# Token routing for a mixture of experts: rows scattered through DRAM in place of products with permutation matrices

## The chip, the cores and the metric

The kernel runs on one NeuronCore of a Trainium2 chip. The metric is the device time of one execution in microseconds; smaller is better.

## What is computed

A trunk of two layers over 512 tokens of width 1024, all float32. Each layer has three attention branches, gates, an output projection, and then a mixture of 32 experts, each token going to two of them:

```python
def hier_route(t, w_rg, b_rg, w_re, b_re):
    g_prob = jax.nn.softmax((t @ w_rg + b_rg).astype(F32), axis=-1)
    g_idx = jnp.argmax(g_prob, axis=-1)
    g_p = jnp.max(g_prob, axis=-1)
    e_logits = (t @ w_re + b_re).astype(F32).reshape(-1, N_GROUPS, EXPERTS_PER_GROUP)
    in_group = jnp.take_along_axis(e_logits, g_idx[:, None, None], axis=1)[:, 0]
    e_prob = jax.nn.softmax(in_group, axis=-1)
    top_p, top_i = lax.top_k(e_prob, TOP_K)
    top_p = top_p / jnp.sum(top_p, axis=-1, keepdims=True)
    weights = g_p[:, None] * top_p
    experts = (g_idx[:, None] * EXPERTS_PER_GROUP + top_i).astype(jnp.int32)
    return experts, weights
...
    # moe_forward: rows sorted by expert; for each expert e and its rows xb
        hid = jax.nn.silu(xb @ w_gate[e]) * (xb @ w_up[e])
        return hid @ w_down[e]
    # times the weight, summed per token
```

## The kernel before, in words

Every engine runs a program of its own; semaphores order them. `v(...)` and `own(...)` on VectorE are an operation with a wait for its own end. PE is TensorE, DVE VectorE, ACT ScalarE, POOL GpSimd; SP issues most DMAs, in the order in which its program lists them.

**The routing of a layer.** TensorE computes the router logits (L859). VectorE finds group and experts per token as one-hot tiles `sel1` and `sel2` (L1618 to L1642). TensorE turns the selections into ranks: products of `cand` with a strict upper triangle and with ones give each token its rank within its expert, and each expert its count (L866, L869: 14 products, two records each). ScalarE writes the normalised rows, features reordered, as `xnH` (L1203); VectorE writes what the rounding of the fast float type loses as `xnL` (L1656). VectorE makes `cnt`, `start` and the position of each of the 1024 (token, expert) rows in sorted order, `destf` (L1663 to L1670). From it, for each quarter q of 256 positions, it makes one-hot matrices `pick` (L1676, L1679); TensorE multiplies `xnH` and `xnL` by them (L881, 64 products per quarter), and ScalarE takes the result times the gain into `hsT`, the sorted rows with features on the partitions (L1217). Between the quarters VectorE orders the experts by count (L1686 to L1707, with one product of TensorE, L886): experts 0 and 1 are put first so that their weights can be loaded ahead, the rest follow by count. Then it works out the rows of the output buffer `ybuf` in DRAM (L1711 to L1728).

**The expert phase.** 32 experts in that order, in a first body of eight (L936) and a loop over three more. An expert takes one or two windows of 64 sorted rows; the first two have two each. For each window VectorE copies 64 columns of `hsT` into `xw` (L1734), TensorE runs gate and up (L893, L894), ScalarE the silu (L1226), VectorE the product (L1737), TensorE the turn (L901) and down (L907, L908), and ScalarE evicts (L1249) and issues the stores into `ybuf` (L1252). TensorE's order is: input products of expert p, then turn and down of expert p - 1. VectorE's order is: windows of p, hidden products of p; between the windows and the hidden products of the first expert it works out the tables of overflow windows (L1757 to L1793).

**The weights.** Six buffers of 2 MB hold three tensors each of two experts. SP loads experts 0 and 1 ahead (L542), waits for the order (L555), and from then on issues gate and up of expert p when the input products of p - 2 are done (`gu_done`) and down of p - 1 when the down products of p - 3 are done (L551).

**After the experts** POOL gathers two rows of `ybuf` per token with eight indirect DMAs of 128 rows (L598), and VectorE adds them to the residual (L1470).

Of the kernel before, what the change touches and what calls it, by code (L numbers as in the profile page):

```python
# [30 lines left out]
P = 128  # L31
D = 1024
# [19 lines left out]
NQ = SLOTS // QW  # L52
# [78 lines left out]
def arrived_at(l, j, p):  # L131

    return 64 * j + 16 * (16 * l + p // 2 + 1)

# [42 lines left out]
def _build(nc, ctx, a, out):  # L177
# [97 lines left out]
    xnH = at("xnH", [P, TT, D], 52, F32R)  # L275
    xnL = at("xnL", [P, TT, D], 0, F32R)
    pick = at("pick", [P, 2, TT, QW], 68, F32R)
# [31 lines left out]
    selp = tuple(bank[0][:, 160 + 128 * i:288 + 128 * i].rearrange("p (t e) -> p t e", t=TT) for i in range(2))  # L309
    picked = bank[3][:, 0:TT * NE].rearrange("p (t e) -> p t e", t=TT)  # L310
# [54 lines left out]
    xn_high = sem("xn_high")  # L365
    split_ready = sem("split_ready")
    pick_ready = sem("pick_ready")
    perm_done = sem("perm_done")
    perm_out = sem("perm_out")
# [91 lines left out]
    def _(sp):  # L461
# [67 lines left out]
        for l in range(DEPTH):  # L529
# [59 lines left out]
    def _(pool):  # L589
# [3 lines left out]
        for l in range(DEPTH):  # L593
            pool.wait_ge(tab_ready, l + 1)
# [19 lines left out]
    def _(pe):  # L614
# [188 lines left out]
        for l in range(DEPTH):  # L803
# [68 lines left out]
            pe.wait_ge(split_ready, l + 1)  # L872
            for q in range(NQ):
                pe.wait_ge(pick_ready, NQ * l + q + 1)
                for k in range(KT):
                    g = cnt_["perm"]
                    cnt_["perm"] += 1
                    wait(pe, perm_out, g - 3)
# [4 lines left out]
                    mm.then_inc(perm_done, 1)  # L883
                if q == 1:
                    pe.wait_ge(sort_in, l + 1)
                    pe.matmul(bank[2][0:1, 0:3 * NE], ones[0:NE, 0:1], krhs[0:NE].rearrange("p a e -> p (a e)"),  # L886
                              start=True, stop=True).then_inc(sort_done, 1)
            pe.wait_ge(perm_out, cnt_["perm"])
# [23 lines left out]
            def inward(j, p):  # L912
# [4 lines left out]
                for w in range(n):  # L917
                    pe.wait_ge(xw_ready, W + w + 1)
                    wait(pe, hid_done, W + w - 1)
                    gate_up((q0 + w) % 2, wg, wu, gu_done)  # L920

# [49 lines left out]
    def _(act):  # L971
# [148 lines left out]
        for l in range(DEPTH):  # L1120
# [81 lines left out]
            for t in range(TT):  # L1202
                act.activation(xnH[:, t, :].rearrange("p (k d) -> p k d", k=KT), xres[:, t, :].rearrange("p (d k) -> p k d", k=KT),  # L1203
                               ACT.Copy, scale=rstd[:, t:t + 1]).then_inc(xn_high, 1)
                own(xn_high)
# [7 lines left out]
            for q in range(NQ):  # L1213
# [661 lines left out]
```

## Time and profile before

| | us |
|---|---|
| three runs, median (lowest to highest) | 2350.85 (2347.99 to 2351.11) |
| the profiled execution | 2350.66 |
| its span, first to last instruction | 2348.9 |
| TensorE matmul busy | 2076.3 (88%) |
| VectorE busy | 855.6 (36%) |
| ScalarE busy | 724.5 (31%) |
| GpSimd busy | 27.1 (1%) |
| bytes moved by DMA | 535.20 MB |

Times in the rows are microseconds from the start of the span unless a column says ns. A busy share is an average over stages with different limits; matmuls are pipelined, so a busy TensorE is not one at its peak. The granted TensorE clock is a share of 2.4 GHz; 0.50 is the lower level, 1.2 GHz. In a timeline, the bracket at a row's end is the engine's idle time before it and what ended that.

### The profile page before, as it was taken

To read this page: it belongs to the slowest core of one execution; us is meant where nothing else is said; L and a number is where in the kernel's file an instruction comes from. 1 tells how busy PE (TensorE), PEld (TensorE's weight loads), DVE (VectorE), ACT (ScalarE), POOL (GpSimd) and SP (SyncE) were. 2 spreads that over 40 slices of the span, in tenths; PEclk is the share of its full clock that TensorE was granted. 3 is DMA by queue.
4 is the path that set the end of the run, shared out by engine and by line. 5 is a ranking of instruction groups with operands and counts; after the bars stand their busy time and mean duration, and the time that the engine had idled before them with its cause. 6 is when DMAs were issued, how large, how long until landed. Compare 5 with 4: busy or idle time off the path is not lost.

```text
span 2348.9 us, 30624 instructions
## 1 busy us (share of the span) xinstructions
PE 2076.3 (88%) x11324; PEld 1333.9 (57%) x11324; DVE 855.6 (36%) x1810; ACT 724.5 (31%) x1380; POOL 27.1 (1%) x31
## 2 busy tenths in 40 slices
PE   7999899999799899989769988999888989998993
PEld 5976866779753333333368777678786333333331
DVE  3556565445640000000074756543657100000002
ACT  3257456351421111111123655644332111111111
POOL 0000000000000000000010000000000000000001
PEclk9999999999799999999979999999988999999996
DMA  7284301214229999999832121111340899999994
GB/s 221 83 288 151 108 37 37 108 38 163 87 116 423 425 424 428 429 428 429 366 108 72 55 72 48 58 64 52 126 158 1 348 430 427 427 429 428 423 428 173
DMA packets 94295, 535.20 MB, mean 228 GB/s; under 512 B 21408, under 2 KB 23840, under 8 KB 69280
## 3 DMA queue, kind: packets, MB, share of 16 engines
q1 hardware_dynamic: 78448, 482.74, 50.4%
q0 software_dynamic: 2928, 29.89, 3.7%
q10 hardware_dynamic: 12800, 20.98, 2.4%
q8 instruction: 75, 1.23, 0.2%
q14 instruction: 44, 0.36, 0.0%
HBM read 510.51 MB, written 44.04 MB: 236 GB/s over the span
## 4 chain that ended last, share of the span: by engine, by line
PE 70%; DMA 12%; DVE 8%; issue 4%; ACT 3%; POOL 1%; SPq 0%; DVEq 0%; ACTq 0%; POOLq 0%
PE bank L893 18%; DMA ring<-in_w_exp_up 11%; PE bank L627 9%; PE bank L628 9%; PE bank L629 9%; PE bank L907 8%; PE bank L701 3%; PE bank L881 3%; PE bank L736 2%; ACT wH L1026 1%; PE bank L894 1%; PE bank L750 1%; PE bank L638 1%; PE bank L901 1%; PE bank L746 1%
## 5 line engine op out<-in xcount | busy, mean ns | idle before, releaser
L893 PE MATMUL bank<-ring,xw 128*64 128x512 f32 x1280 | 580.9, 610 | 59.8 <-DMA ring<-in_w_exp_up 36.8
L894 PE MATMUL bank<-ring,xw 128*64 128x512 f32 x1280 | 581.5, 611 | 0.0
L893 PEld LDWEIGHTS bank<-ring,xw 128*64 128x64 f32 x1280 | 177.9, 141 | 416.9 <-issue 416.9
L1737 DVE TENSOR_TENSOR hid<-sg,bank 64x512 f32<-64x512 f32 x80 | 55.0, 691 | 852.9 <-ACT sg L1226 852.5
L907 PE MATMUL bank<-ring,hidT 128*64 128x512 f32 x640 | 289.4, 599 | 37.6 <-issue 37.1
L908 PE MATMUL bank<-ring,hidT 128*64 128x512 f32 x640 | 291.3, 603 | 0.0
L627 PE MATMUL bank<-wH,hH 128*128 128x256 f32 x832 | 241.0, 290 | 11.6 <-DVE hL L1347 5.5
L629 PE MATMUL bank<-wH,hL 128*128 128x256 f32 x832 | 237.9, 286 | 0.0
L628 PE MATMUL bank<-wL,hH 128*128 128x256 f32 x832 | 236.8, 285 | 0.0
L1226 ACT ACTIVATE sg<-bank 64x512 f32<-64x512 f32 x80 | 47.1, 588 | 565.0 <-PE bank L894 564.9
L627 PE MATMUL bank<-hH,wH 128*128 128x512 f32 x448 | 188.9, 422 | 3.6 <-ACT av L993 2.6
L907 PEld LDWEIGHTS bank<-ring,hidT 128*64 128x64 f32 x640 | 83.1, 138 | 177.9 <-issue 177.9
L628 PE MATMUL bank<-hL,wH 128*128 128x512 f32 x448 | 179.9, 401 | 0.0
L894 PEld LDWEIGHTS bank<-ring,xw 128*64 128x64 f32 x1280 | 178.2, 141 | 0.0
L629 PE MATMUL bank<-hH,wL 128*128 128x512 f32 x448 | 177.5, 396 | 0.0
L627 PEld LDWEIGHTS bank<-wH,hH 128*128 128x128 f32 x832 | 160.2, 193 | 17.0 <-DVE hL L1347 7.9
L629 PEld LDWEIGHTS bank<-wH,hL 128*128 128x128 f32 x832 | 160.0, 192 | 0.0
L628 PEld LDWEIGHTS bank<-wL,hH 128*128 128x128 f32 x832 | 159.7, 192 | 0.2
L1392 DVE TENSOR_TENSOR wL<-ring,wH 128x2048 fp32r<-128x2048 f32 x50 | 114.4, 2292 | 118.4 <-ACT wH L1026 78.7
L1249 ACT ACTIVATE ysb<-bank 128x512 f32<-128x512 f32 x80 | 47.8, 597 | 287.4 <-PE bank L908 284.4
L1026 ACT ACTIVATE wH<-ring 128x2048 fp32r<-128x2048 f32 x46 | 88.1, 1916 | 133.1 <-PE bank L629 130.4
L1433 DVE TENSOR_REDUCE mx<-bank 128x1 f32<-128x512 f32 (+1 forms) x160 | 102.0, 638 | 69.3 <-issue 35.1
(253 smaller groups left out, 2829.4 us busy)
## 6 DMA issues: line engine op xcount, KB each, us to landing
ring<-in_w_exp_gate SPq DMA_DIRECT2D x64, 2048.0 KB, 13.5
ring<-in_w_exp_up SPq DMA_DIRECT2D x64, 2048.0 KB, 18.4
ring<-in_w_exp_down SPq DMA_DIRECT2D x64, 2048.0 KB, 16.7
ring<-in_w_in SPq DMA_DIRECT2D x22, 2048.0 KB, 7.7
ybuf<-ysb ACTq DMA_DIRECT2D x160, 128.0 KB, 9.7
ring<-in_w_out SPq DMA_DIRECT2D x4, 2048.0 KB, 8.3
ring<-in_w_mem_kv SPq DMA_DIRECT2D x2, 2048.0 KB, 12.8
ring<-in_w_up_a SPq DMA_DIRECT2D x2, 2048.0 KB, 30.6
```

Of the source, the lines that this page charges most:

```text
L627: pe.matmul(dst, lH, rH, start=(k == 0), stop=False)
L628: pe.matmul(dst, lH, rL, start=False, stop=False)
L629: return pe.matmul(dst, lL, rH, start=False, stop=(k == n - 1))
L701: mm = pe.matmul(b[:], qT[r, j, tok], kT[r, kb, :], start=True, stop=True)
L881: mm = pe.matmul(bank[4 + g % 4][:, 0:QW], part[:, t, k * P:(k + 1) * P], pick[:, q % 2, t, :], start=(t == 0 and part is xnH), stop=(t == ...
L893: first = pe.matmul(bank[q][0:WIN, :], xw[q][:, k, :], g[:, k, :], start=(k == 0), stop=(k == KT - 1))
L894: last = pe.matmul(bank[q][WIN:P, :], xw[q][:, k, :], u[:, k, :], start=(k == 0), stop=(k == KT - 1))
L907: first = pe.matmul(bank[4 + q][0:WIN, :], hidT[q][:, f, :], w[:, f, 0:512], start=(f == 0), stop=(f == 3))
L908: last = pe.matmul(bank[4 + q][WIN:P, :], hidT[q][:, f, :], w[:, f, 512:D], start=(f == 0), stop=(f == 3))
L1026: act.activation(parts_of(n)[0], w, ACT.Copy).then_inc(act_high, 2)
L1392: dve.tensor_tensor(L, w, H.bitcast(F32), ALU.subtract).then_inc(first_split if n < 2 else split_done, 1)
L1433: v(dve.tensor_reduce(mx[:, q:q + 1], bank[m][:, 0:cols], AX.X, ALU.max))
```

## The change

- The ranks come from 5 products (10 records) in place of 14: one tile `chosen` of five blocks of 32 columns (the last zero), multiplied by the triangle over all columns and by ones over ever fewer.
- `xnL`, `pick` and the products with them are gone. ScalarE writes the same rows as plain float32 (`xnP`). VectorE casts the positions to integers (`spreadi`), and POOL writes each token's row to its two places in a DRAM buffer `xbuf`, in eight indirect DMAs of 128 rows of 4 KB.
- When all eight have landed, SP loads `xbuf` back in eight blocks of 128 rows (six buffers); TensorE transposes a block in two halves of four, VectorE takes each half times the gain into `hsT`.
- Blocks 0 and 1 are turned ahead of the first window, blocks 2 and 3 after its input products, 4 to 7 after the second's. VectorE takes block 0 ahead of the first expert's windows, blocks 1 to 3 and 4 to 7 ahead of its two hidden products.
- The overflow tables are worked out in three pieces, between windows and hidden products of experts 2, 3 and 4 (counted from 0). `selp` and `picked`, copies in PSUM, are gone.

The diff, cut to its core:

```diff
@@ sync
             for p in range(2):
                 first_loads(p)
+            sp.wait_ge(spread_done, 16 * 2 * TT * (l + 1))
+            for b in range(NB):
+                if b >= NSTAGE:
+                    sp.wait_ge(block_turned, 2 * (NB * l + b - NSTAGE) + 2)
+                sp.dma_start(blocks[:, b % NSTAGE, :], xbuf[b * P:(b + 1) * P, :]).then_inc(block_in[b % NSTAGE], 16)
             sp.wait_ge(ranks_ready, l + 1)
@@ gpsimd
+            pool.wait_ge(xn_scaled, TT * (l + 1))
+            pool.wait_ge(spread_ready, l + 1)
+            for t in range(TT):
+                for j in range(2):
+                    pool.indirect_dma_start(
+                        out=xbuf[:, :], out_offset=bass.IndirectOffsetOnAxis(ap=spreadi[:, j, t:t + 1], axis=0),
+                        in_=xnP[:, t, :], in_offset=None,
+                    ).then_inc(spread_done, 16)
@@ tensor
-            for t in range(TT):
-                for u in range(t + 1):
-                    mm = pe.matmul(bank[1][:, t * NE:(t + 1) * NE], upper[:] if u == t else ones[:], cand[:, u, :],
-                                   start=(u == 0), stop=(u == t))
-            for u in range(TT):
-                mm = pe.matmul(bank[1][:, TT * NE:(TT + 1) * NE], ones[:], cand[:, u, :], start=(u == 0), stop=(u == TT - 1))
+            picks = chosen[:].rearrange("p t e -> p (t e)")
+            pe.matmul(bank[1][:, 0:(TT + 1) * NE], upper[:], picks, start=True, stop=False)
+            for u in range(1, TT + 1):
+                mm = pe.matmul(bank[1][:, u * NE:(TT + 1) * NE], ones[:], picks[:, 0:(TT + 1 - u) * NE], start=False, stop=(u == TT))
             mm.then_inc(rank_done, 1)
...
-                    for t in range(TT):
-                        for part in (xnH, xnL):
-                            mm = pe.matmul(bank[4 + g % 4][:, 0:QW], part[:, t, k * P:(k + 1) * P], pick[:, q % 2, t, :],
-                                           start=(t == 0 and part is xnH), stop=(t == TT - 1 and part is xnL))
...
+            def turn_block(b):
+                pe.wait_ge(block_in[b % NSTAGE], 16 * (blocks_before(l, b) + 1))
+                for h in range(2):
+                    g = 2 * (NB * l + b) + h
+                    wait(pe, block_out, g - 3)
+                    for k in range(4):
+                        c0 = (4 * h + k) * P
+                        tr = pe.transpose(bank[4 + g % 4][:, k * P:(k + 1) * P], blocks[:, b % NSTAGE, c0:c0 + P], ident[:])
+                    tr.then_inc(block_turned, 1)
...
+            turn_block(0)
+            turn_block(1)
+
+            def later_blocks(w):
+                for b in ((2, 3), (4, 5, 6, 7))[w]:
+                    turn_block(b)
             for p in range(8):
-                inward(0, p)
+                inward(0, p, later_blocks if p == 0 else lambda w: None)
+                if p == 1:
+                    pe.wait_ge(block_out, 2 * NB * (l + 1))
@@ vector
-            for t in range(TT):
-                dve.wait_ge(xn_high, TT * l + t + 1)
-                low, high = (x[:, t, :].rearrange("p (k d) -> p k d", k=KT) for x in (xnL, xnH))
-                ins = dve.scalar_tensor_tensor(out=low, in0=xres[:, t, :].rearrange("p (d k) -> p k d", k=KT),
-                                               scalar=rstd[:, t:t + 1], in1=high.bitcast(F32), op0=ALU.mult, op1=ALU.subtract)
...
+            dve.tensor_copy(spreadi[:], destf[:]).then_inc(spread_ready, 1)
...
+            def take_block(b):
+                for h in range(2):
+                    g = 2 * (NB * l + b) + h
+                    dve.wait_ge(block_turned, g + 1)
+                    dve.tensor_tensor(hsT[:, 4 * h:4 * h + 4, b * P:(b + 1) * P],
+                                      bank[4 + g % 4][:].rearrange("p (k t) -> p k t", k=4),
+                                      gcolP[:, l, 4 * h:4 * h + 4].unsqueeze(2).broadcast_to([P, 4, P]), ALU.mult).then_inc(block_out, 1)
+                    own(block_out)
...
+            take_block(0)
             windows(0, 0)
+
+            def later_blocks(w):
+                for b in ((1, 2, 3), (4, 5, 6, 7))[w]:
+                    take_block(b)
+            products(0, 0, later_blocks)
+            windows(0, 1)
...
             for p in range(1, 8):
-                windows(0, p)
+                if p > 1:
+                    windows(0, p)
+                if p == 2:
+                    overflow_counts()
+                if p == 3:
+                    overflow_tables()
+                if p == 4:
+                    overflow_rows()
                 products(0, p)
```

## Rows read from the trace of the kernel before

**Rows 1.** Profile page, part 4: the chain that ended last, by line

```profile
PE bank L893 18%; DMA ring<-in_w_exp_up 11%; PE bank L627 9%; PE bank L628 9%; PE bank L629 9%; PE bank L907 8%; PE bank L701 3%; PE bank L881 3%; PE bank L736 2%; ACT wH L1026 1%; PE bank L894 1%; PE bank L750 1%; PE bank L638 1%; PE bank L901 1%; PE bank L746 1%
```

**Rows 2.** Table of stretches, first layer: stretch, length, busy per engine, clock, DMA, GB/s

```profile
620.00:630.00 10.00, 2.15 (x10) 2.18 (x11) 9.52 (x27) 0.00 (x0) 0.00 (x0) 0.50 0.00 0
630.00:640.00 10.00, 10.00 (x80) 10.00 (x80) 6.17 (x26) 4.76 (x10) 0.00 (x0) 0.93 0.01 2
680.00:690.00 10.00, 9.97 (x34) 3.40 (x36) 0.11 (x1) 0.00 (x0) 0.00 (x0) 0.70 0.88 374
690.00:700.00 10.00, 9.73 (x50) 4.01 (x48) 1.72 (x3) 1.86 (x4) 0.00 (x0) 1.00 0.19 54
700.00:710.00 10.00, 10.00 (x50) 4.04 (x48) 0.00 (x0) 1.19 (x2) 0.00 (x0) 1.00 1.01 421
```

**Rows 3.** Timeline of SP's queue, first layer: start us, us, operation

```profile
677.22 0.36 SPq L551 DMA_DIRECT2D ring<-in_w_exp_gate  x1
...
697.17 0.35 SPq L551 DMA_DIRECT2D ring<-in_w_exp_gate  x1
...
705.60 0.33 SPq L551 DMA_DIRECT2D ring<-in_w_exp_down  x1
```

**Rows 4.** Timeline of TensorE, first layer

```profile
596.54 1.06 PE L660 MATMUL bank<-ident,xn 128*128 128x128 f32 x8 [0.74 <-issue]
...
613.02 0.64 PE L866 MATMUL bank<-cand,upper 128*128 128x32 f32 x2 [6.39 <-DVE cand L1642]
...
617.32 1.89 PE L869 MATMUL bank<-cand,ones 128*128 128x32 f32 x8
...
663.08 0.61 PE L893 MATMUL bank<-ring,xw 128*64 128x512 f32 x1 [2.25 <-DVE xw L1734]
...
680.03 1.09 PE L893 MATMUL bank<-ring,xw 128*64 128x512 f32 x1 [2.99 <-DVE xw L1734]
```

**Rows 5.** Timeline of VectorE, first layer

```profile
600.33 1.29 DVE L1330 TENSOR_TENSOR hT<-bank,gcols 128x512 f32<-128x512 f32 x2 [0.25 <-PE bank L660]
...
614.14 8.15 DVE L1656 SCALAR_TENSOR_TENSOR xnL<-xres,rstd,xnH 128x1024 fp32r<-128x1024 f32 x4
622.33 0.19 DVE L1663 COPY cnt<-bank 128x32 f32<-128x32 f32 x1
...
624.33 0.28 DVE L1670 TENSOR_REDUCE destf<-cand 128x4 f32<-128x128 f32 x1
...
648.88 0.18 DVE L1711 TENSOR_SCALAR incl<-cnt 128x32 f32<-128x32 f32 x1
...
657.99 0.17 DVE L1728 CAST desti<-desth 128x8 int32<-128x8 f32 x1
662.51 0.76 DVE L1734 COPY xw<-hsT 128x512 f32 x2 [4.35 <-issue]
...
713.01 0.69 DVE L1737 TENSOR_TENSOR hid<-sg,bank 64x512 f32<-64x512 f32 x1 [13.57 <-ACT sg L1226]
```

**Rows 6.** Timeline of TensorE, second layer: the same two places

```profile
1756.49 0.64 PE L866 MATMUL bank<-cand,upper 128*128 128x32 f32 x2 [6.40 <-DVE cand L1642]
...
1823.28 1.08 PE L893 MATMUL bank<-ring,xw 128*64 128x512 f32 x1 [2.95 <-DVE xw L1734]
```

**Rows 7.** Line 598, the indirect gathers, and one of them in POOL's timeline

```profile
L598 POOL DMA_INDIRECT gath<-ybuf,desti x16: 932/1158/3053, 1173.8 to 2326.3; - x16
...
DMA to landing us min/median/max: 4.3/5.4/6.4
...
1175.07 3.05 POOL L598 DMA_INDIRECT gath<-ybuf,desti  x1 [0.30 <-issue]
```

**Rows 8.** DMA queues and issues: packets, MB, share; KB each, us to landing

```profile
q10 hardware_dynamic: 12800, 20.98, 2.4%
...
ybuf<-ysb ACTq DMA_DIRECT2D x160, 128.0 KB, 9.7
...
ring<-in_w_in SPq DMA_DIRECT2D x2, 1024.0 KB, 5.4
```

More of the change, by code:

```diff
@@ L133, in arrived_at, with blocks_before @@
     return 64 * j + 16 * (16 * l + p // 2 + 1)
+def blocks_before(l, b):
+    return l * len(range(b % NSTAGE, NB, NSTAGE)) + b // NSTAGE
 def last_of(j):
@@ L274, in _build @@
     hsT = at("hsT", [P, KT, SLOTS + 2 * WIN], 16)
-    xnH = at("xnH", [P, TT, D], 52, F32R)
-    xnL = at("xnL", [P, TT, D], 0, F32R)
-    pick = at("pick", [P, 2, TT, QW], 68, F32R)
+    spreadi = at("spreadi", [P, 2, TT], 14, I32)
+    chosen = at("chosen", [P, TT + 1, NE], 14.25)
+    xnP = at("xnP", [P, TT, D], 52)
+    blocks = at("blocks", [P, NSTAGE, D], 52)
     xw = [at(f"xw{q}", [P, KT, WIN], 2 * q) for q in range(2)]
@@ L364, in _build @@
     tab_ready = sem("tab_ready")
[L365 to L369, printed above, removed]
+    xn_scaled = sem("xn_scaled")
+    spread_ready = sem("spread_ready")
+    spread_done = sem("spread_done")
+    block_in = [sem(f"block_in{i}") for i in range(NSTAGE)]
+    block_turned = sem("block_turned")
+    block_out = sem("block_out")
     pad_done = sem("pad_done")
@@ L920, in inward @@
                     gate_up((q0 + w) % 2, wg, wu, gu_done)
+                    between(w)
             def outward(j, p):
@@ L1212, in _ @@
             own(gexp_done)
-            for q in range(NQ):
-                for k in range(KT):
-                    g = (NQ * l + q) * KT + k
-                    act.wait_ge(perm_done, g + 1)
-                    act.activation(hsT[:, k, q * QW:(q + 1) * QW], bank[4 + g % 4][:, 0:QW], ACT.Copy,
-                                   scale=gcolP[:, l, k:k + 1]).then_inc(perm_out, 1)
-                    own(perm_out)
             act.wait_ge(ranks_ready, l + 1)
@@ L1744, in windows, with products @@
                     take_window((q0 + w) % 2, w, s0, xw_ready)
-            def products(j, p):
+            def products(j, p, between=lambda w: None):
                 n, _, W, q0 = place(l, j, p)
                 for w in range(n):
+                    between(w)
                     dve.wait_ge(silu_done, W + w + 1)
@@ L1789, in _, with overflow_counts @@
-            v(dve.tensor_scalar(ovr[:, 0], ovr[:, 0], float(NE - 1), None, ALU.min))
-            dve.tensor_copy(ove, ovr[:, 0])
-            dve.tensor_copy(ovs, ovr[:, 1])
-            dve.tensor_copy(ovw, ovr[:, 2])
-            v(dve.tensor_copy(ovn, cum[:, NE - 1:NE]))
-            dve.sem_inc(tab_ready, 1)
-            products(0, 0)
-            for p in range(1, 8):
-                windows(0, p)
+            def overflow_counts():
+                v(dve.tensor_scalar(cap, rk, float(NDOUBLE), float(WIN), ALU.is_lt, ALU.mult))
+                v(dve.tensor_scalar(cap, cap, float(WIN), None, ALU.add))
+                v(dve.tensor_tensor(over, c0, cap, ALU.subtract))
+                v(dve.tensor_scalar(n_ov, over, 0.0, None, ALU.is_gt))
+                for q in range(1, SEQ // WIN - 1):
+                    v(dve.tensor_scalar(t_, over, float(WIN * q), None, ALU.is_gt))
+                    v(dve.tensor_tensor(n_ov, n_ov, t_, ALU.add))
+                v(dve.tensor_tensor_scan(cum, ones[0:1, 0:NE], n_ov, 0.0, ALU.mult, ALU.add))
+                v(dve.tensor_tensor(exc, cum, n_ov, ALU.subtract))
+                v(dve.scalar_tensor_tensor(out=t_, in0=exc, scalar=float(-WIN), in1=cap, op0=ALU.mult, op1=ALU.add))
+                v(dve.tensor_tensor(at_s, t_, s0, ALU.add))
@@ new lines, in overflow_rows @@
+            def overflow_rows():
+                for q in (1, 2):
+                    v(dve.scalar_tensor_tensor(out=ovr[:, q], in0=no, scalar=float(WIN), in1=ovr[:, q], op0=ALU.mult, op1=ALU.add))
+                v(dve.scalar_tensor_tensor(out=ovr[:, 3], in0=ovr[:, 2], scalar=float(ROWS), in1=ovr[:, 3], op0=ALU.is_ge, op1=ALU.mult))
+                v(dve.tensor_tensor(ovr[:, 2], ovr[:, 2], ovr[:, 3], ALU.add))
+                v(dve.tensor_tensor(ovr[:, 2], ovr[:, 2], ovr[:, 4], ALU.add))
+                for q, most in ((1, SLOTS), (2, YROWS - WIN)):
+                    v(dve.tensor_scalar(ovr[:, q], ovr[:, q], 0.0, float(most), ALU.max, ALU.min))
+                v(dve.tensor_scalar(ovr[:, 0], ovr[:, 0], float(NE - 1), None, ALU.min))
+                dve.tensor_copy(ove, ovr[:, 0])
+                dve.tensor_copy(ovs, ovr[:, 1])
+                dve.tensor_copy(ovw, ovr[:, 2])
+                v(dve.tensor_copy(ovn, cum[:, NE - 1:NE]))
+                dve.sem_inc(tab_ready, 1)
```

135 lines of the change are left out of this document (45 added, 90 removed).

## The prediction

> **What bounds the kernel now.** I read three views in this order: the chain that ended last, the table of stretches, the queue that issues the expert weights. On the chain [rows 1] the reader should see that the routing products (L881) are 3% and that the wait for expert weights (ring<-in_w_exp_up) is 11%. The expert phase runs at the DMA's pace: from 700 us on it moves 421 GB/s at a share of 1.01 [rows 2]. Ahead of that the DMA rests: nothing moves at 620 to 640 us, and 54 GB/s at 690 to 700 us [rows 2]. The queue says why [rows 3]. The third expert's gate and up weights go out at 677.22, when the first expert's products are done; the fourth's at 697.17, when the second's are; the third's down weights at 705.60. Two tensors of 2 MB last 10 us at 421 GB/s, so the first pair is in by 687 us and the DMA waits; with the pair at 697.17 it starts and does not stop. So **the end of a layer follows the end of the second expert's input products** (here 697.2), and whatever moves TensorE's start on the second expert (680.03 [rows 4]) moves the layer one for one. The layers do the same: from the first rank product to that start it is 680.03 - 613.02 = 67.0 us in the first and 1823.28 - 1756.49 = 66.8 us in the second [rows 4, 6]. The gain is sought in these two stretches alone.
>
> **The change part by part**, as the time from the first rank product (613.02) to the start of the second expert. What goes: the four splits xnL, 8.15 us, behind which VectorE copies the counts only at 622.33 although the ranks were done at 617.32 + 1.89 = 619.2; the pick matrices; the 256 products of L881 in each layer, between 627.9 and the start at 663.08; and VectorE's overflow tables between 662.51 and 680.03 [rows 4, 5]. What stands in their place:
> 1. The zeroing of the last block of chosen, ahead of the logits: 0.15 us, one small operation.
> 2. Ranks: before, 28 records in 6.2 us, 0.22 each (613.02 to 619.2) [rows 4]; now 10 records, wider at the start: 2.6 us (bounds 2.1 and 3.2).
> 3. Counts to positions: 622.33 to 624.61 as before, 2.3 us, and one cast, 0.2: 2.5 us [rows 5]. ScalarE's scaled rows are ready earlier, as before.
> 4. POOL issues eight indirect DMAs. The trace has no scatter; the nearest rows are the gathers of the same 128 rows of 4 KB: 0.93 us at least, 1.16 in the middle, 3.05 at most, and 0.30 between two [rows 7]. VectorE is busy in this stretch with operations of 0.2 to 0.3 us, so I take 1.5 us from start to start, and 0.2 to begin: 0.2 + 7 x 1.5 = 10.7 us (bounds 8.8, and 13.3 at 1.87 each).
> 5. The last one lands 5.4 us after its issue (4.3 to 6.4) [rows 7], with the semaphore 5.5. A write into DRAM could take longer: the 128 KB writes of ybuf land in 9.7 us, but beside the weight stream. Their queue moves 20.98 MB in 2.4% of 2348.9 us, 372 GB/s [rows 8], so 4.2 MB want 11.3 us, within terms 4 and 5 together.
> 6. Block 0 back: a 1 MB load lands in 5.4 us [rows 8], 2.5 of them bytes at 421 GB/s, so 2.9 + 1.2 = 4.1 us (2.9 to 5.4). SP issues these loads while it would wait anyway; the two that wait for a free buffer stand ahead of the wait for the ranks, and of the third expert's weights, which are due only after the first expert.
> 7. Eight transposes at half clock (1.06 us at full [rows 4]), then the second half's eviction, 0.65 [rows 5]: 2.1 + 0.7 = 2.8 us.
> 8. Reading the window's start and copying it: TensorE's idle of 2.25 us ahead of 663.08 holds this and one eviction of 0.5 [rows 4]: 1.7 us.
> 9. First window: two windows last 14.1 us at full clock (663.08 to 677.22) [rows 3, 4], 7.05 each. TensorE comes from idle, at 0.50 [rows 2]. Before, the stretch from 630 to 640 stood at 0.93 on average, so the routing products ran at 1.2 GHz until about 631.4, 3.5 us of them. Work that needs 3.5 us at half clock costs 1.75 us more than at full; the transposes bear part of that already: 1.3 us on top (0 to 3): 8.35.
> 10. Blocks 2 and 3: 16 transposes, 2.1 us. 11. Second window: 7.05.
> 12. Blocks 4 to 7: VectorE's pace, 0.6 for the first half, then eight evictions of 0.7: 6.2 us. 13. The product of hidden values, 0.7, and the window copy, 0.45 [rows 5]: 1.15.
> Sum: 0.15 + 2.6 + 2.5 + 10.7 + 5.5 + 4.1 + 2.8 + 1.7 + 8.35 + 2.1 + 7.05 + 6.2 + 1.15 = **54.9 us** against 67.0 and 66.8: 12.1 and 11.9 us gained. The half clock with which the second expert starts today (0.70 on average over 680 to 690, after 2.99 us of idle [rows 2, 4]) stays, as I leave it an idle of about 3 us.
>
> Edits at nothing. The destination arithmetic (648.88 to 658.16, 9.3 us [rows 5]) and the sort follow the cast on VectorE and end near 631 us, before block 0 is there at 638; without that cover each microsecond over would be one on the path. The overflow tables go behind the window copies of experts 2 to 4, where VectorE idles 13.57 us ahead of a hidden product [rows 5]; the longest of the three pieces fits. ScalarE loses 32 evictions per layer and waits for nothing new. TensorE's wait for block 0 has the first expert queued behind it, which has nothing else to do; VectorE's same wait holds only the window copy. The stream carries the same bytes as before from the second expert's end, and the 8.4 MB of scatter and reload fall into the stretch where the DMA rests.
>
> One rule speaks against the edit. POOL's issue beside VectorE's long subtraction takes 3.05 us instead of 0.93 [rows 7]. The Trainium skill (SBUF — State Buffer, section "SBUF: two separate sides") says that GpSimd cannot write its descriptors while VectorE holds the port they share, and gives 620 ns alone against about 3100 ns beside a copy. By it the issues wait only for the end of the present operation, here 0.3 us, which is about the 1.5 us taken from the rows.
>
> **The rivals.** A, the slower side: POOL is held at every issue, as at 1175.07: 3.35 us from start to start [rows 7], 7 x 1.85 = 13.0 us more; and the last write lands as ybuf's do, 9.7 instead of 5.4 us [rows 8], 4.3 more. That is 17.3 us per layer, **2361 us**. It decides once the time from the cast to the last landing is over 28 us instead of 16. For it: VectorE has hardly a gap in that stretch. Against: its operations are short, and the gather's middle value is 1.16 us.
> B: the moved tables are not covered. Copy to copy they occupy VectorE under 17.5 us today, some 14 without the copies and hidden products; if all of that delays experts 2 to 4, **2355 us**, no difference. Against: 13.57 us of idle per expert, and the DMA sets the pace there.
> C, faster: POOL goes at 1.23 us per issue (2 us less), the transposes raise the clock before the first window (1.3 less), and no half clock falls on the second expert, because its idle is shorter (3.0 less, 17.1 - 14.1 [rows 3, 4]): 6.3 us more per layer, **2314 us**. For it: 2.25 us of idle ahead of 663.08 cost no clock. Against: I count 3 us of idle.
>
> **How the numbers follow.** The profiled execution took 2350.66 us (span 2348.9), 0.2 from the median of 2350.85. 2350.66 - 24.0 = 2326.7 us. Forecast 0.65, A 0.14, B 0.06, C 0.15. The bounds stacked on the forecast: fast -0.5 (ranks), -1.9 (issue), -1.2 (landing), -1.2 (load), -1.3 and -3.0 (clock), so -9.1 per layer and 2308; slow +0.6, +2.6, +1.0, +1.3, +1.7 (clock), +1.0 (evictions), so +8.2 and 2343. The range takes these in, 2308 to 2344, and leaves out A and B. Measurement of this kernel can tell about 0.2% (4.7 us) from no change. Faster by more: forecast and C, 0.80; within: B, 0.06; slower: A, 0.14.
>
> **What would show it.** Right: the second expert's first product 53 to 57 us after the first rank product in both layers; eight issues of POOL at about 1.5 us; the fourth expert's weights issued 12 us earlier and the DMA at its full share from there on; the expert phase itself as long as before. Wrong: issues of 2 us and more; a last landing over 8 us; a gap in the DMA's share after the stream has begun, or TensorE waiting for a hidden product of experts 2 to 4; a clock of 0.50 through the whole first expert. The forecast falls most easily at terms 4 to 6, 20 us that rest on gathers and weight loads, not on a scatter.

## The result and the profile after

| | before | after |
|---|---|---|
| four runs each, on one chip: median (lowest to highest), us | 2350.75 (2347.99 to 2351.11) | 2320.84 (2319.74 to 2321.28) |
| ratio, 95% interval | | 0.9875 (0.9857 to 0.9892) |
| the profiled execution, its span | 2350.66, 2348.9 | 2319.74, 2317.9 |
| GpSimd busy | 27.1 | 41.9 |
| bytes moved by DMA | 535.20 MB | 551.93 MB |

The kernel became 29.9 us faster; 24.0 were forecast. On the chain by line the routing products, 3% before [rows 1], are gone; the gate products (L893, now L907) have 20% for 18%, and the wait for the weights its 11%. From the profile page of the changed kernel:

```profile
PE bank L907 20%; DMA ring<-in_w_exp_up 11%; PE bank L647 9%; PE bank L648 9%; PE bank L649 9%; PE bank L921 8%; PE bank L721 3%; PE bank L756 3%; ACT wH L1049 1%; PE bank L908 1%; PE bank L770 1%; PE bank L915 1%; PE bank L658 1%; PE bank L766 1%; PE bank L879 1%
```

TensorE's timeline after, first and second layer (answers rows 4 and 6). The first and last row of each layer bound the stretch that the prediction summed:

```profile
611.27 0.90 PE L885 MATMUL bank<-chosen,upper 128*128 128x160 f32 x2 [6.44 <-DVE chosen L1659]
611.97 1.75 PE L887 MATMUL bank<-chosen,ones 128*128 128x128 f32 x8
...
634.17 3.67 PE L901 MATMUL bank<-ident,blocks 128*128 128x128 f32 x16 [15.01 <-DMA blocks<-xbuf]
638.55 1.09 PE L907 MATMUL bank<-ring,xw 128*64 128x512 f32 x1 [0.71 <-DVE xw L1733]
...
647.93 1.97 PE L901 MATMUL bank<-ident,blocks 128*128 128x128 f32 x16
...
656.85 4.27 PE L901 MATMUL bank<-ident,blocks 128*128 128x128 f32 x32
664.78 1.08 PE L907 MATMUL bank<-ring,xw 128*64 128x512 f32 x1 [3.66 <-DVE xw L1733]
...
1741.15 0.90 PE L885 MATMUL bank<-chosen,upper 128*128 128x160 f32 x2 [6.44 <-DVE chosen L1659]
...
1768.18 1.08 PE L907 MATMUL bank<-ring,xw 128*64 128x512 f32 x1 [0.57 <-DVE xw L1733]
...
1775.96 1.96 PE L901 MATMUL bank<-ident,blocks 128*128 128x128 f32 x16
...
1792.80 0.61 PE L907 MATMUL bank<-ring,xw 128*64 128x512 f32 x1 [3.65 <-DVE xw L1733]
```

The reader should see four things. The first rank product to the second expert's start is 664.78 - 611.27 = 53.5 us in the first layer and 1792.80 - 1741.15 = 51.65 in the second, against 67.0 and 66.8. TensorE idles 15.01 us ahead of block 0, where it once ran products. The first expert starts at 1.09 us a product, half clock. And the second expert's first product waits 3.66 us.

POOL's timeline in the first layer, first and last of the eight scatters (the nearest rows before were the gathers [rows 7]):

```profile
617.18 1.02 POOL L610 DMA_INDIRECT xbuf<-xnP,spreadi  x1 [483.54 <-DVE spreadi L1675]
...
626.06 0.95 POOL L610 DMA_INDIRECT xbuf<-xnP,spreadi  x1 [0.30 <-issue]
```

SP's queue, first layer, and then the second (answers rows 3):

```profile
630.86 7.33 SPq L566 DMA_DIRECT2D blocks<-xbuf  x8
657.15 0.36 SPq L558 DMA_DIRECT2D ring<-in_w_exp_gate  x1
...
681.84 0.33 SPq L558 DMA_DIRECT2D ring<-in_w_exp_gate  x1
...
1808.63 0.33 SPq L558 DMA_DIRECT2D ring<-in_w_exp_gate  x1
```

SP's first load of a block follows the last landing, so 630.86 - 626.06 = 4.8 us is the last scatter's way. The fourth expert's weights go out at 681.84, 70.6 us after the first rank product (84.15 before), and at 1808.63, 67.5 us after it (82.35 before). I call this **the stretch** from here on; it repeats within 0.15 us, while the time of a run moves by some microseconds.

VectorE's timeline (answers rows 5):

```profile
613.82 0.19 DVE L1667 COPY cnt<-bank 128x32 f32<-128x32 f32 x1 [1.99 <-PE bank L887]
...
616.15 0.17 DVE L1675 CAST spreadi<-destf 128x8 int32<-128x8 f32 x1
...
629.21 0.17 DVE L1720 CAST desti<-desth 128x8 int32<-128x8 f32 x1
...
657.54 5.77 DVE L1726 TENSOR_TENSOR hsT<-bank,gcolP 128x512 f32<-128x512 f32 x8 [5.25 <-PE bank L901]
...
697.71 0.69 DVE L1736 TENSOR_TENSOR hid<-sg,bank 64x512 f32<-64x512 f32 x1 [9.50 <-ACT sg L1242]
...
713.05 0.69 DVE L1736 TENSOR_TENSOR hid<-sg,bank 64x512 f32<-64x512 f32 x1 [5.75 <-ACT sg L1242]
```

The destinations end at 629.38, 4.8 us before block 0 is on TensorE. With a piece of the tables behind each window copy, VectorE still idles 9.50 and 5.75 us ahead of the hidden products of the third and fourth expert (8.32 at the fifth): the moved tables are covered.

Table of stretches after (columns as in rows 2):

```profile
620.00:630.00 10.00, 0.00 (x0) 0.00 (x0) 8.14 (x37) 0.00 (x0) 5.50 (x6) 0.50 0.93 366
630.00:640.00 10.00, 5.12 (x20) 3.86 (x22) 3.38 (x6) 0.00 (x0) 0.00 (x0) 0.50 0.84 307
...
660.00:670.00 10.00, 6.33 (x22) 2.36 (x23) 4.63 (x8) 0.00 (x0) 0.00 (x0) 0.69 0.87 369
...
700.00:710.00 10.00, 10.00 (x49) 3.99 (x47) 6.96 (x11) 1.19 (x2) 0.00 (x0) 1.00 0.98 411
```

Where the DMA rested before (nothing at 620 to 640 us [rows 2]) it now moves 366 and 307 GB/s, scatter and reload. The granted clock is 0.50 there, and 0.69 on average where the second expert starts; from 700 us on the DMA is at its full share, as before.

**Where the 31.0 us of span went.** The stretches are 13.6 and 14.9 us shorter. The time from the fourth expert's load to the first gather, called **the stream** from here on, is 477.8 and 476.65 us against 476.6 and 477.3. The remaining 2.5 us lie in code that is the same: 1.75 ahead of the first rank product, 1.2 between the layers, 0.1 after the last gather, less 0.5 for those two. Such parts move by about this much between profiles (the first rank product started at 610.00 in another profile of the changed kernel, 611.27 in this one, and between 610.00 and 613.18 over all). The change is worth 28.5 us by the stretches, 27.9 by the time to the first gather of each layer.

The streams move too. In the seven profiles below whose code behind the stretch is the changed kernel's, they last 475.95 to 478.3 us in the first layer and 472.6 to 476.5 in the second. So what a stretch gains or loses need not arrive whole in the time of a run, and below both are given.

### The profile page after: what moved, and what is told of

It is laid out like the page before. It is cut to its first block, busy times and chain, and to the rows that moved or that the text cites. A ratio compares the mean times of both kernels' runs of the same rounds, so it can differ in the third digit from the quotient of the medians.

```text
span 2317.9 us, 29672 instructions
## 1 busy us (share of the span) xinstructions
PE 2028.3 (88%) x10904; PEld 1277.9 (55%) x10904; DVE 837.1 (36%) x1762; ACT 694.0 (30%) x1316; POOL 41.9 (2%) x47
## 2 busy tenths in 40 slices
DMA packets 98901, 551.93 MB, mean 238 GB/s; under 512 B 21921, under 2 KB 24353, under 8 KB 73889
## 4 chain that ended last, share of the span: by engine, by line
PE 71%; DMA 13%; DVE 7%; issue 4%; ACT 3%; POOL 1%; SPq 0%; DVEq 0%; ACTq 0%; POOLq 0%
PE bank L907 20%; DMA ring<-in_w_exp_up 11%; PE bank L647 9%; PE bank L648 9%; PE bank L649 9%; PE bank L921 8%; PE bank L721 3%; PE bank L756 3%; ACT wH L1049 1%; PE bank L908 1%; PE bank L770 1%; PE bank L915 1%; PE bank L658 1%; PE bank L766 1%; PE bank L879 1%
## 5 line engine op out<-in xcount | busy, mean ns | idle before, releaser
L907 PE MATMUL bank<-ring,xw 128*64 128x512 f32 x1280 | 586.8, 615 | 55.9 <-DMA ring<-in_w_exp_up 33.7
L907 PEld LDWEIGHTS bank<-ring,xw 128*64 128x64 f32 x1280 | 178.9, 142 | 415.6 <-issue 415.6
L647 PEld LDWEIGHTS bank<-wH,hH 128*128 128x128 f32 x832 | 160.5, 193 | 17.1 <-DVE hL L1363 7.9
```

The lines of the kernel that those rows point to most:

```text
L647: pe.matmul(dst, lH, rH, start=(k == 0), stop=False)
L907: first = pe.matmul(bank[q][0:WIN, :], xw[q][:, k, :], g[:, k, :], start=(k == 0), stop=(k == KT - 1))
```

## The experiments

Eleven kernels were run, each beside the kernel before on the same chip. "Stretches" are those just defined, first and second layer. The first question was what of the 28.5 us belongs to which part of the change.

**1. The tables alone.** The kernel before, with the overflow tables moved as the change moves them:

```diff
             windows(0, 0)
-            c0, s0, rk = cnt[0:1], start[0:1], key[0:1]
...
             products(0, 0)
             for p in range(1, 8):
                 windows(0, p)
+                if p == 2:
+                    overflow_counts()
+                if p == 3:
+                    overflow_tables()
+                if p == 4:
+                    overflow_rows()
                 products(0, p)
```

> The kernel before with one part of the change alone: the overflow tables are worked out in three pieces behind the window copies of experts 2, 3 and 4; routing by products as before. Theory (the layer ends as much earlier as TensorE starts the second expert earlier): today TensorE idles 2.99 us ahead of the second expert, since its windows stand behind the tables, and then runs some 3 us longer than at full clock in the first layer, 1.5 in the second. Without the tables in between the idle is one hidden product and one window copy, some 1.5 us, and the clock stays: 1.5 + 3.0 and 1.5 + 1.5 us, about 7 us in all, 2343.5 us. Rival (the tables were hidden, only the routing counts): 2350.7 us, no difference. Second rival (moved behind experts 2 to 4 they delay those hidden products): slower than 2350.7, up to 2380.

Measured: 2347.5 us (2343.02 to 2351.08, 10 runs) against 2352.18, ratio 0.9977 (0.9968 to 0.9987); stretches 81.91 and 81.69, 2.2 and 0.7 us shorter. TensorE, first layer, at the second expert:

```profile
678.38 0.97 PE L893 MATMUL bank<-ring,xw 128*64 128x512 f32 x1 [2.10 <-DVE xw L1734]
...
679.14 1.06 PE L893 MATMUL bank<-ring,xw 128*64 128x512 f32 x1
```

Its wait falls from 2.99 [rows 4] to 2.10 us, not to the 1.5 that I expected: the hidden product and the window copy stand there without the tables as well. Nor did the clock stay: the next products ran at 1.06 us. Alone the move is worth 3 us by the stretches and 5.4 by the ratio, of the 7 expected.

**2. The tables put back.** The changed kernel, with the tables between the first window copies and the first hidden product, as before:

```diff
             take_block(0)
             windows(0, 0)
+            overflow_counts()
+            overflow_tables()
+            overflow_rows()
             products(0, 0, later_blocks)
             windows(0, 1)
...
-                if p == 2:
-                    overflow_counts()
-                if p == 3:
-                    overflow_tables()
-                if p == 4:
-                    overflow_rows()
```

> The changed kernel with the tables put back between the first expert's windows and its first hidden product (on partition 0 of idle buffers, as their old place is now taken by the blocks). VectorE is then busy from about 638.7 to 653.2 us and takes blocks 1 to 3 only after that, until 657.5; TensorE turns blocks 4 to 7 from 656.9 on and waits for bank space. Theory (VectorE's takes have 3 us of slack there): 0.5 to 3 us per layer later, 2322 to 2327 us. Rival (all 14.5 us of the tables come back onto the path): 2350 us, and the scatter would have brought nothing by itself.

Measured: 2334.76 us (2333.72 to 2336.71, 4 runs), ratio 0.9928 (0.9911 to 0.9945); stretches 77.71 and 77.52, longer by 7.1 and 10.0 us. Both expectations missed. First TensorE, then VectorE:

```profile
648.09 1.09 PE L901 MATMUL bank<-ident,blocks 128*128 128x128 f32 x8
654.42 1.94 PE L901 MATMUL bank<-ident,blocks 128*128 128x128 f32 x8 [5.24 <-DVE hsT L1726]
656.29 1.12 PE L907 MATMUL bank<-ring,xw 128*64 128x512 f32 x1
...
653.31 0.13 DVE L1804 CAST ovtab<-ovc 1x1 int32<-1x1 f32 x1
653.58 4.32 DVE L1726 TENSOR_TENSOR hsT<-bank,gcolP 128x512 f32<-128x512 f32 x6
```

TensorE turns block 2, and for block 3 it needs two of the four PSUM banks in which block 1 still lies. VectorE takes block 1 only when the tables are done, at 653.58. So TensorE waits 5.24 us in the middle of the first expert, and then runs at half clock again (1.12 us a product at 656.29). By the stretches the tables cost 3 us ahead of the old routing and 17.2 ahead of the new one. By the ratios it is 5.4 and 12.5 us, as this run's second stream was 4 us shorter than the changed kernel's, which I can't explain. The order of the tables is a condition of the new routing, not an extra.

**3. The old rank products** in the changed kernel:

```diff
-            pe.matmul(bank[1][:, 0:(TT + 1) * NE], upper[:], picks, start=True, stop=False)
-            for u in range(1, TT + 1):
-                mm = pe.matmul(bank[1][:, u * NE:(TT + 1) * NE], ones[:], picks[:, 0:(TT + 1 - u) * NE], start=False, stop=(u == TT))
+            for t in range(TT):
+                for u in range(t + 1):
+                    mm = pe.matmul(bank[1][:, t * NE:(t + 1) * NE], upper[:] if u == t else ones[:], chosen[:, u, :],
+                                   start=(u == 0), stop=(u == t))
+            for u in range(TT):
+                mm = pe.matmul(bank[1][:, TT * NE:(TT + 1) * NE], ones[:], chosen[:, u, :], start=(u == 0), stop=(u == TT - 1))
```

> The changed kernel with the 14 rank products of before (28 records) in place of 5 (10 records). Ranks took 6.2 us before and 2.55 after; nothing else waits in between. Theory: 3.65 us later per layer, +7.3, 2328.1 us. Rival (the ranks are covered, as VectorE worked on its split until 3 us after them in the kernel before): no difference from 2320.8.

Measured: 2325.09 us (2324.43 to 2326.91, 4 runs), ratio 0.9887 (0.987 to 0.9903); the first expert starts 3.7 us later in both layers, the stretches are longer by 2.7 and 3.5. Of the 3.6 us the products save in a layer, 3.1 on average arrive in the stretch. Not all of it arrives in the time: at the first gather the layers are 2.7 us longer and 0.5 us shorter than the changed kernel's, since the second stream is 4 us shorter here as well, and by the two ratios the kernel lost 2.8 us, not the 7.3 expected.

**4. Sixteen scatters in place of eight**, the first eight into a second buffer (SP waits for all of them):

```diff
-            for t in range(TT):
+            for to, t in [(to, t) for to in (xbuf2, xbuf) for t in range(TT)]:
                 for j in range(2):
                     pool.indirect_dma_start(
-                        out=xbuf[:, :],
+                        out=to[:, :],
```

> The changed kernel with the eight scatters issued twice, first into a second DRAM buffer that nobody reads, then into the real one; the reload waits for all sixteen. Theory (one for one): eight more issues at 1.26 us from start to start, 10.1 us per layer, +20.2, 2341 us. If the DMA rather than the issue sets the scatter's pace (0.5 MB at 372 GB/s is 1.41 us), 11.3 us per layer, 2343.5. Rival (the gain comes from elsewhere, the stretch is partly hidden): under +10 us.

Measured: 2339.51 us (2335.78 to 2341.8, 4 runs), ratio 0.9949 (0.9932 to 0.9965); stretches 80.79 and 77.96, longer by 10.2 and 10.5. POOL, the ninth and the last issue of the first layer:

```profile
628.02 0.95 POOL L611 DMA_INDIRECT xbuf<-xnP,spreadi  x1 [0.30 <-issue]
...
636.84 0.95 POOL L611 DMA_INDIRECT xbuf<-xnP,spreadi  x1 [0.30 <-issue]
```

Seven intervals in 8.82 us, 1.26 each, so eight more issues are 10.1 us, and the stretch is longer by just that: up to the weight stream **one for one** holds. At the first gather 8.9 us of it are left in both layers, and by the two ratios the kernel lost 17.4 us of the 20.2 expected. The last one lands 5.4 us after its issue, 0.6 more than with eight, so POOL's issue sets the pace and the writes keep up with it.

**5. VectorE with long operations beside the scatter**, the price of rival A: behind the cast four copies of 128 x 3072 in the first layer, two sums of two inputs in the second, nothing of which is used.

```diff
             own(spread_ready)
+            if l == 0:
+                for _ in range(4):
+                    v(dve.tensor_copy(scratch[:], xres[:, 0:3, :]))
+            else:
+                for _ in range(2):
+                    v(dve.tensor_tensor(scratch[:], xres[:, 0:3, :], xres[:, 1:4, :], ALU.add))
```

> The changed kernel with long VectorE operations beside the scatter: in the first layer four copies of 128x3072 between SBUF tiles (about 1.6 us each), in the second two sums of the same size with two inputs in SBUF (about 3.2 us each), right after the cast of the positions. Read by POOL's timeline, not by the total. Theory A (POOL's issue waits for the end of such an operation, as at 1175.07 before): issues of 1.6 to 2.5 us in the first layer and 2 to 4 us in the second, back to 0.95 when they are over. Rival (the issue does not depend on VectorE): 0.95 us throughout. Third (copies hold it, sums do not): slow in the first layer alone.

Measured: 2329.06 us in one run. POOL in both layers, then VectorE:

```profile
618.11 2.85 POOL L611 DMA_INDIRECT xbuf<-xnP,spreadi  x1 [482.80 <-DVE spreadi L1676]
621.27 3.28 POOL L611 DMA_INDIRECT xbuf<-xnP,spreadi  x1 [0.30 <-issue]
624.86 0.95 POOL L611 DMA_INDIRECT xbuf<-xnP,spreadi  x1 [0.30 <-issue]
...
1751.19 3.47 POOL L611 DMA_INDIRECT xbuf<-xnP,spreadi  x1 [573.48 <-DVE spreadi L1676]
1754.97 3.06 POOL L611 DMA_INDIRECT xbuf<-xnP,spreadi  x1 [0.31 <-issue]
1758.34 0.95 POOL L611 DMA_INDIRECT xbuf<-xnP,spreadi  x1 [0.30 <-issue]
...
617.29 7.14 DVE L1680 COPY scratch<-xres 128x3072 f32<-128x3072 f32 x4
...
1750.44 6.75 DVE L1683 TENSOR_TENSOR scratch<-xres 128x3072 f32<-128x3072 f32 x2
```

Beside copies of 1.78 us an issue takes 2.85 or 3.28 us and ends when a copy has just ended (the second at 624.55, the last copy at 624.43). Beside sums of 3.37 us it ends 0.85 us after one has ended. As soon as VectorE is back at operations of 0.2 to 0.3 us, an issue takes 0.95. Rival A's mechanism exists; in the changed kernel its condition doesn't. The Trainium skill (SBUF — State Buffer, section "A bandwidth-pool intuition that's wrong (but worth ruling out)") has an issue blocked until VectorE's operation ends, plus some 115 ns. The trace agrees in the distance, 0.10 and 0.12 us behind the end of a copy, but not in which copy: the first issue began during the first copy, which ended at 619.07, and ended behind the second, at 620.96. The same page of the Trainium skill (section "Who interferes with whom") infers that a sum of two inputs doesn't hold up the writing of descriptors; 3.47 and 3.06 us against 0.95 speak against it here, and the measurement decides.

**6. and 7. A delay at the fourth or at the seventh expert.** Is it really the DMA that carries the expert phase from the first loads on? 19 idle products (the identity with itself, into a bank not in use), some 4 us, ahead of the input products of expert 3 or of expert 6 (counted from 0) of the first body; for the latter the condition is p == 6:

```diff
             for p in range(8):
+                if p == 3:
+                    idle_work(19)
                 inward(0, p, later_blocks if p == 0 else lambda w: None)
```

> The changed kernel with 19 products of the identity with itself (4.1 us of TensorE at full clock) ahead of the input products of expert 3 in both layers. In the changed kernel the weight queue has no store yet there: expert 5's weights go out when expert 3's products end (712.51) and the bytes ahead of them are through at about 712. Theory (until the queue has a store, a delay of TensorE is a delay of the stream): 4 us per layer, +8, 2329 us. Rival (the DMA carries the phase from its first load on, as the prediction had it): no difference, 2321.

> The same 4.1 us of TensorE ahead of expert 6 instead, where the weights already make TensorE wait. Theory: covered by the wait for weights, within 2 us of the changed kernel, 2321. Rival (TensorE's own time counts there too): +8 us, 2329.

Measured: delay_3 2323.56 us (2320.32 to 2327.21, 4 runs), delay_6 2314.78 (2313.85 to 2318.23, 4 runs), ratios 0.9882 (0.9857 to 0.9906) and 0.9849 (0.9827 to 0.9872). The stretches are the same (70.5 and 67.5). The streams of delay_3 take 480.3 and 479.8 us, those of delay_6 476.8 and 475.1, those of the changed kernel 477.8 and 476.65. One stretch of the table of stretches, of delay_3 and then of delay_6:

```profile
700.00:800.00 100.00, 89.36 (x424) 36.98 (x426) 18.02 (x40) 11.74 (x23) 0.00 (x0) 0.98 0.99 414
```

```profile
700.00:800.00 100.00, 91.55 (x428) 37.30 (x426) 15.72 (x36) 11.19 (x21) 0.00 (x0) 0.97 1.01 426
```

At expert 6 the delay is hidden. At expert 3 it costs 3.5 and 4.6 us against delay_6, 2.5 and 3.1 against the changed kernel, and the DMA moves 414 in place of 426 GB/s, as if it had rested for 3 of the 100 us. In SP's queue the gate weights of experts 5, 6 and 7 (counted from 0) go out 4.8 us later than in the changed kernel, both measured from the fourth expert's load of the first layer; for experts 14 to 16 it is 0.8 us. So TensorE still sets the pace at the fourth expert, and the DMA only later; how much of the delay reaches the end these runs show only to some 2 us, as two profiles of the changed kernel itself differ by up to 2.8 us at single loads. By the ratios delay_3 lost 1.6 to 3.8 us against the two measurements of the changed kernel, of the 8 expected. (That delay_6 lies below the changed kernel's own times is not in the stretches. From the first gather of the first layer to the first rank product of the second 579.2 us pass in it, as in most of these variants, and 581.5 in the changed kernel; the code is the same, and I have no cause for it.)

**8. TensorE kept busy.** What are the two stretches at half clock worth? 52 idle products ahead of block 0 and 8 behind block 7:

```diff
+            idle_work(52)
             turn_block(0)
             turn_block(1)
...
                     turn_block(b)
+                if w == 1:
+                    idle_work(8)
```

> The changed kernel with work without use for TensorE while it waits: 52 products of the identity ahead of block 0 (8 at half clock and 44 at full, about 12.9 us of a wait of 15.0) and 8 after block 7 (1.7 us of a wait of 3.66). Theory (the half clock after idle costs what the rows show): 1.0 us less on the first transposes, 2.3 and 0.7 us less on the first window, 3.0 and 1.7 us less on the second expert, first and second layer: 9.7 us in all, 2311 us. Rival (the clock falls for a reason other than TensorE's idle, or the products make block 0 wait): no gain, or up to 10 us slower.

Measured: 2313.9 us (2311.55 to 2319.08, 4 runs), ratio 0.9849 (0.9826 to 0.9873); stretches 67.73 and 65.48, shorter by 2.8 and 2.0, half of what I expected. TensorE, and under it two rows of the table of stretches:

```profile
636.49 1.09 PE L905 MATMUL bank<-ident,blocks 128*128 128x128 f32 x8 [2.21 <-DMA blocks<-xbuf]
...
640.28 1.09 PE L911 MATMUL bank<-ring,xw 128*64 128x512 f32 x1 [0.81 <-DVE xw L1740]
...
666.40 0.61 PE L911 MATMUL bank<-ring,xw 128*64 128x512 f32 x1 [1.87 <-DVE xw L1740]
...
636.00:638.00 2.00, 1.35 (x10) 1.12 (x11) 0.72 (x2) 0.00 (x0) 0.00 (x0) 1.00 1.00 342
638.00:640.00 2.00, 1.47 (x8) 1.07 (x6) 0.96 (x2) 0.00 (x0) 0.00 (x0) 0.51 1.03 418
```

The second expert now starts at 0.61 us a product and keeps it: the end of the stretch, from its start to the load, falls from 17.1 and 15.8 to 14.1 us in both layers. The first expert of the first layer does not: the idle products ended 2.2 us before block 0 was there, eight transposes ran at full clock, and then the clock fell.

**9. The same without that gap**, 60 products, and the second expert's windows copied ahead of the second hidden product:

```diff
+            idle_work(60)
             turn_block(0)
...
                 for w in range(n):
                     between(w)
+                    if isinstance(j, int) and (j, p, w) == (0, 0, 1):
+                        windows(0, 1)
                     dve.wait_ge(silu_done, W + w + 1)
...
             products(0, 0, later_blocks)
-            windows(0, 1)
```

> The changed kernel with TensorE kept at work ahead of block 0 to within 0.5 us in place of 2.2 to 2.6 us (60 products of the identity instead of the 52 of the run before, in which the clock was at full ahead of block 0 and fell to half 2 us later), the 8 products after block 7, and the second expert's windows copied ahead of the hidden product instead of behind it. Theory (the idle of 2.2 us ahead of block 0 was what cost the clock): transposes 1.0 us and the first window 2.3 us shorter in the first layer, 1.0 and 0.7 in the second, and 0.7 us less by the order, all on top of the 4.8 us of the run before: 11 us below the changed kernel of the same call. Rival (the transposes and the 0.8 us waits for the window themselves let the clock fall): no more than 6.3 us below it.

**10. The changed kernel again**, in the same comparison:

> The changed kernel itself once more, on the same chip as the next two, so that they have it beside them. 2320.8 us, give or take 3; the stretch from the first rank product to the fourth expert's weights 70.5 us in the first layer and 67.5 in the second.

Measured: the changed kernel 2318.83 us (2317.73 to 2322.71, 4 runs), ratio 0.9866 (0.9851 to 0.9881), stretches 70.42 and 67.50; warm_full **2310.54** (2309.57 to 2313.22, 5 runs), ratio 0.9829 (0.9816 to 0.9842), stretches 65.24 and 65.20. That is 8.3 us less, 7.5 by the stretches, where I expected 11 and at most 6.3 by the rival; it beats both kernels. TensorE in warm_full:

```profile
636.02 1.09 PE L905 MATMUL bank<-ident,blocks 128*128 128x128 f32 x8 [0.22 <-DMA blocks<-xbuf]
637.28 1.09 PE L905 MATMUL bank<-ident,blocks 128*128 128x128 f32 x8 [0.16 <-DMA blocks<-xbuf]
639.82 0.61 PE L911 MATMUL bank<-ring,xw 128*64 128x512 f32 x1 [1.45 <-DVE xw L1740]
646.84 1.97 PE L905 MATMUL bank<-ident,blocks 128*128 128x128 f32 x16
...
663.67 0.61 PE L911 MATMUL bank<-ring,xw 128*64 128x512 f32 x1 [1.86 <-DVE xw L1740]
```

The clock stays full, and the first window takes 646.84 - 639.82 = 7.0 us in place of 9.4. What I expected beyond that isn't there: the transposes are faster, but the first product still starts 27.25 us after the first rank product (27.28 in the changed kernel), as TensorE now waits 1.45 us for VectorE's evictions and copy and took up block 0 half a microsecond later. And the new order of copy and hidden product brought nothing: ahead of the second expert TensorE waits 1.86 us, 1.87 in warm_both.

**11. All eight blocks ahead of the first window**, so that nothing stands between the windows:

```diff
-            turn_block(0)
-            turn_block(1)
+            for b in range(NB):
+                turn_block(b)
...
-            take_block(0)
+            for b in range(NB):
+                take_block(b)
             windows(0, 0)
```

> The changed kernel with all eight blocks turned and taken ahead of the first window, none between the windows. Theory (turning the late blocks between the windows hides part of it): VectorE's sixteen takes last 11.5 us from block 0 on, so the first window starts some 10 us later, and the second expert needs no turns in between, 1.9 and 6.5 us less but a wait of 3 us for silu, hidden product and window: 3 us later per layer in sum, +6 against the changed kernel. Rival (the order does not matter): within 1 us; or the stretch becomes shorter.

Measured: 2320.55 us (2319.14 to 2329.14), ratio 0.9881 (0.9861 to 0.9901); stretches 71.61 and 69.85, 1.2 and 2.35 us longer than in change_again. The spread of the blocks between the windows is worth 3.5 us by the stretches, of the 6 expected; the time alone can't show it. The clock is not the same in the two, either: here the first expert starts at 0.61 us a product, falls to 1.06 after four, and takes 15.9 us for its two windows, 16.4 in the changed kernel.

## Why the prediction was right, and where not

**Which stretch counts** was right: 28.5 of the 31.0 us lie in the two stretches, from the first rank product to the fourth expert's load. Of the 5.9 us by which the forecast of 24.0 fell short, 4.5 lie there, 3.0 of them in the second layer; the rest lies outside the stretches, and nothing in the forecast foresaw it. The second expert's first product came at 53.5 us in the first layer, but at 51.65 in the second, below the 53 to 57 named for both. The terms, as the traces of the first layer give them:

| term | forecast | measured |
|---|---|---|
| 1 memset | 0.15 | 0, under the step before |
| 2 ranks | 2.6 | 2.55 |
| 3 counts and cast | 2.5 | 2.5 |
| 4 POOL's issues | 10.7 | 9.7: 0.86 to begin, 7 x 1.27 |
| 5 last landing | 5.5 | 4.8 |
| 6 block 0 back | 4.1 | 3.3 |
| 7 transposes, eviction | 2.8 | 2.8 |
| 8 window copy | 1.7 | 1.6 |
| 9 first window | 8.35 | 9.4 (7.8 in the second layer) |
| 10 blocks 2, 3 | 2.1 | 1.9 |
| 11 second window | 7.05 | 7.0 |
| 12 blocks 4 to 7 | 6.2 | 6.5 |
| 13 hidden product, copy | 1.15 | 1.5 |
| sum | 54.9 | 53.5 (51.65 in the second layer) |

- **Terms 4 to 6** were too high by 2.5 us together. The small operations of VectorE cost POOL nothing, 1.27 us from issue to issue, near the gathers' least, 0.93 + 0.30 [rows 7]; I had put 1.5 between the gathers' rows, and the upper bound of 1.87 stood on no row. On the other side POOL begins 0.86 us after the cast, not 0.2. The scatter's landing is nearer to a load's 5.4 us [rows 8] than to the 9.7 of ybuf's writes. The Trainium skill (DMA: Bandwidth & Descriptors, section "Anatomy of one DMA — SWDGE (gpsimd) path") fits a DMA that GpSimd issues with 2.0 us and its bytes at 436 GB/s. Carried over to a load that SP issues, that would be an estimate of 3.2 us for term 6; 3.3 was measured.
- **Term 9**, the clock, was mis-sized, and both ways. I had the 16 transposes bear part of the half clock. In the first layer they bore none that shows: the first ten products, to 642.8, ran at 1.06 us and more. In the second layer the clock came up with the third, at 1769.05, which is 1.6 us and most of that layer's larger gain; why the two layers differ there is not shown. The runs with idle products show by taking it away that the half clock is what the window paid for: 7.0 us at full clock.
- **"The half clock with which the second expert starts today stays"** was right: 17.1 us from its start to the load, 17.14 before, and 15.8 against 15.6 in the second layer, where the first products now run at full clock (0.61 us at 1792.80) and the clock falls behind them; 14.1 where idle products fill the wait.
- **"One for one"** was right up to the fourth expert's load: double_scatter adds 10.1 us per layer and gets 10.2 and 10.5. To the end of the layer it was put too strongly: 8.9 us are left at the first gather, and of old_ranks' 3.5 us in the second layer none. So was its reason. "With the pair at 697.17 it starts and does not stop" holds only while TensorE runs on unhindered; delay_3 shows that a delay at the fourth expert is still paid in part. In the changed kernel nothing stands there that costs TensorE time, so the step gave the right number.
- **The overflow tables "at nothing"** was right where they now stand. What the text left out is what they would cost in their old place: it gave the move no value of its own, and it is what 12.5 to 17 us of the gain depend on, through the PSUM banks.
- **Rival A** fell: 0.95 us per issue, last landing 4.8 us. **Rival B** fell: 9.50, 5.75 and 8.32 us of idle ahead of the hidden products. **Rival C** came true in one of three parts, POOL's pace; its part about the clock is what warm_full then brought about by hand, 7.5 us.

## What to carry to other kernels

Sum the path from the last shared event to the point at which the bound of the next phase takes over, and measure experiments by that stretch: here it repeated within 0.15 us where run times moved by some microseconds. Then look at how much of it the phase behind lets through: here between all of it and, once, nothing. When a step that used an engine is replaced by a wait of that engine, price its clock after the wait as a term of its own; idle products that end right at the wait's end can win it back (0.4% here). And when work is moved out of the way, ask which buffers the engine that did it must free: banks held during that work can cost more than the work.

## What was not expected of the hardware

- Sums of two inputs from SBUF hold up the issue of an indirect DMA, as copies do: 3.47 and 3.06 us against 0.95. Such an issue ended 0.85 us behind a sum, but 0.10 to 0.12 us behind a copy.
- A wait of 2.21 us at full clock was followed by eight products at full clock and then by 0.51 from 638 us on (warm_both), and one of 2.10 us by products at 1.06 (tables_alone), while 2.25 us of idle ahead of 663.08 in the kernel before cost nothing [rows 4], nor did waits of 1.87 us.
- With scattered writes of 128 rows of 4 KB the DMA moved 366 GB/s (620 to 630 us), and they kept up with POOL: with 16 in place of 8 the last landing grows only from 4.8 to 5.4 us.
